# The first eight output chunks of the input projection are summed token chunk by token chunk, beside a modulation that is made column by column

### What is the reference?

```python
mod = jax.nn.silu(c) @ ada_w + ada_b            # 1024 x 6144
shift1, scale1, gate1, shift2, scale2, gate2 = jnp.split(mod[:, None, :], 6, axis=-1)
h = rmsnorm(x, norm1_w) * (1 + scale1) + shift1
proj = h @ w_in                                 # gq, gk, gv, gz, ..., nq, kc, vc, ...
qkv = jax.nn.silu(causal_dwconv(jnp.concatenate([gq, gk, gv], axis=-1), gdn_conv_w))
...                                             # gated delta rule, sparse attention
x = x + gate1 * (mixed.astype(x.dtype) @ w_out)
h2 = rmsnorm(x, norm2_w) * (1 + scale2) + shift2
```

### Which lines change?

A `wk` tile holds one input chunk for all of the first eight output chunks (`gq` and `gk`): tile c needs only chunk c of `h`. The `ada1` tiles are laid out anew, two for each chunk c (shift and scale), each with all of the sum for 128 columns. The stream brings two `ada1` tiles and one `wk` tile for each chunk, then the other sixteen `win` tiles. The eight output chunks are summed side by side in four banks, zeroed first by matmuls of zeros, and drained two banks by DVE and two by ACT. The convolution of the first eight chunks comes beside output chunks 8 to 13, two a step. The `ada` tiles of gate1 come beside chunks 9 to 12; those of shift2 and scale2 come among the levels. Nothing is left out of the computation; the number of tiles and of their products is unchanged.

```diff
+FRONT = KC
...
-STREAM = [("ada1", 16), ("win", 4)] + [("ada2", 1), ("win", 1)] * 8
-STREAM += [("ada2", 2), ("win", 1), ("ada2", 2), ("win", 1), ("ada2", 2), ("win", 1), ("ada2", 2), ("win", 5), ("tok", 2), ("win", 1), ("cmp", 8)]
-STREAM += [("ada2", 2), ("win", 1), ("ada2", 2), ("win", 1), ("ada2", 2), ("win", 1), ("ada2", 2), ("wout", 8), ("up", 2), ("ada2", 8), ("up", 2 * FC - 2), ("down", FC), ("rkmk", 2), ("qq", 8), ("rg", 8), ("rkmk", 6)]
+FRONT = KC
+STREAM = [("ada1", 2), ("wk", 1)] * KC + [("win", 4)] + [("ada2", 2), ("win", 1)] * 4 + [("win", 4), ("tok", 2), ("win", 1), ("cmp", 8)]
+STREAM += [("win", 2), ("ada2", 8), ("win", 1), ("ada2", 8), ("wout", 8), ("up", 2), ("ada2", 8), ("up", 2 * FC - 2), ("down", FC), ("rkmk", 2), ("qq", 8), ("rg", 8), ("rkmk", 6)]
...
+            def ada_columns(c):
+
+                for i in range(2):
+                    g = T["ada1"][2 * c + i]
+                    wait_loaded(pe, g)
+                    for k in range(KC):
+                        last = pe.matmul(ps[group(k % GROUPS), 5 + c % 2, i * P:(i + 1) * P], csl[:, k:k + 1].to_broadcast([P, OWN]), tile(g)[:, k * P:(k + 1) * P],
+                                         start=k < GROUPS, stop=k >= GROUPS, skip_group_check=True)
+                    last.then_inc(ada_used, 1)
+
+            def columns_summed(c):
+                pe.wait_ge(S("ada_kept"), c + 1)
+                for i in range(2):
+                    last = pe.matmul(ps[:, 7, 2 * c + i:2 * c + i + 1], modr[:, c % 2, i * P:(i + 1) * P], block_of[:, 0:1], start=True, stop=True)
+                last.then_inc(S("mod_summed"), 1)
+
+            def front_products(c, first, stop=FRONT):
+                g = T["wk"][c]
+                if first == 0:
+                    pe.wait_ge(S("h_lo"), c + 1)
+                    pe.wait_ge(lo_made, nth(g))
+                for i in range(first, stop):
+                    last = products(pe, g, ps[:, i // 2, (i % 2) * SEQ:(i % 2 + 1) * SEQ], slice(i * P, (i + 1) * P), hhi[:, c, :], hlo[:, c, :], False, False)
+                    if c == KC - 1 and i % 2 and i < FRONT - 1:
+                        last.then_inc(S("front_bank"), 1)
+                if stop == FRONT:
+                    last.then_inc(tile_used, 1)
+
+            pe.wait_ge(S("zeros_made"), 1)
+            for b in range(FRONT // 2):
+                pe.matmul(ps[:, b, :], hlo[:, 6, 0:P], hlo[:, 6:8, :].rearrange("p a b -> p (a b)"), start=True, stop=False, skip_group_check=True)
             pe.wait_ge(S("c_silu"), 1)
-            for n in range(2):
-                for k in range(KC):
-                    ada_product(KC * n + k, ps[:, 1 + n, 0:QW])
-                mod_sum(n, ps[:, 3, KC * n:KC * (n + 1)], modr[:, n, :])
+            ada_columns(0)
+            columns_summed(0)
+            ada_columns(1)
+            columns_summed(1)
+            for c in range(KC - 3):
+                front_products(c, 0, 4)
+                ada_columns(c + 2)
+                front_products(c, 4)
+                columns_summed(c + 2)
+            front_products(KC - 3, 0)
+            ada_columns(KC - 1)
+            front_products(KC - 2, 0, 2)
+            columns_summed(KC - 1)
+            front_products(KC - 2, 2)
+            front_products(KC - 1, 0)
...
             def win(j):
-                win_products(j)
-                if 1 <= j <= 8:
-                    ada_early(2 * KC + j - 1, 1)
-                if 10 <= j <= 13:
-                    ada_early(3 * KC + 2 * (j - 10), 2)
-                if j == 3:
+                win_products(j - FRONT)
+                if j == 9:
                     small_products()
-                if j == 8:
+                if 9 <= j <= 12:
+                    for r in range(2 * (j - 9), 2 * (j - 8)):
+                        ada_product(2 * KC + r, ps[:, 5, 0:QW])
+                if j == 13:
                     decay_sums()
-                if j == 15:
-                    pe.wait_ge(S("ada_kept"), 4)
-                    for n in (2, 3):
-                        mod_sum(n, ps[:, 5, KC * (n - 2):KC * (n - 1)], modr[:, n % 2, :])
+                if j == 14:
+                    mod_sum(KC + 1, ps[:, 5, 0:KC], modr[:, 0, :])
...
-            ada_late(4 * KC + 4, 2)
+            ada_late(3 * KC, 4)
...
+            ada_late(3 * KC + 4, 4)
             scores_compressed()
-            ada_late(4 * KC + 6, 2)
+            ada_late(4 * KC, 4)
             level_x(5)
             win(23)
+            ada_late(4 * KC + 4, 4)
...
+            def front_kept(b):
+
+                if b < FRONT // 2 - 1:
+                    act.wait_ge(S("front_bank"), b + 1)
+                else:
+                    act.wait_ge(tile_used, nth(T["wk"][-1]))
+                for i in range(2):
+                    j = 2 * b + i
+                    act.activation(cv[:, j, :], ps[:, b, i * SEQ:(i + 1) * SEQ], ACT.Identity, scale=prm[:, 32 + 4 * j + 3:32 + 4 * j + 4])
+                act.activation(proj[:, 2 * b:2 * b + 2, :].rearrange("p a b -> p (a b)"), bank(b), ACT.Copy).then_inc(S("front_late"), 1)
+
+            for c in range(KC):
+                norm_hi(0, c)
+                split_hi(act, SPLITS[c + 1])
+            split_hi(act, SPLITS[KC + 1])
+            h_made(0)
+            front_kept(2)
...
+            def columns_kept(c):
+                dve.wait_ge(ada_used, 2 * c + 2)
+                dve.tensor_copy(modr[:, c % 2, :], ps[:, 5 + c % 2, 0:QW]).then_inc(S("ada_kept"), 1)
+
+            def chunk_factors(c):
+                dve.wait_ge(S("mod_summed"), c + 1)
+                dve.tensor_tensor(shifts[:, 0, c:c + 1], ps[:, 7, 2 * c:2 * c + 1], prm[:, 104 + c:105 + c], add)
+                link(dve.scalar_tensor_tensor(gains[:, 0, c:c + 1], ps[:, 7, 2 * c + 1:2 * c + 2], gains[:, 1, c:c + 1], prm[:, c:c + 1], add, mul))
+
+            def chunk_normed(c):
+                dve.scalar_tensor_tensor(tmp[:, c, :], x[:, c, :], gains[:, 0, c:c + 1], rs[:, 0, :], mul, mul).then_inc(S("norm_scaled"), 1)
+                dve.wait_ge(S("h_hi"), c + 1)
+                dve.scalar_tensor_tensor(hlo[:, c, :], tmp[:, c, :], shifts[:, 0, c:c + 1], hhi[:, c, :].bitcast(f32), add, sub).then_inc(S("h_lo"), 1)
+
+            columns_kept(0)
+            chunk_factors(0)
+            columns_kept(1)
+            split_lo(dve, T["wk"][0])
+            dve.wait_ge(S("norm_root"), 1)
+            chunk_normed(0)
+            for c in range(1, KC):
+                split_lo(dve, T["wk"][c])
+                chunk_factors(c)
+                chunk_normed(c)
+                if c < KC - 1:
+                    columns_kept(c + 1)
+
+            def front_kept(b):
+                dve.wait_ge(S("front_bank"), b + 1)
+                for i in range(2):
+                    j = 2 * b + i
+                    dve.tensor_scalar(cv[:, j, :], ps[:, b, i * SEQ:(i + 1) * SEQ], prm[:, 32 + 4 * j + 3:32 + 4 * j + 4], None, mul)
+                link(dve.tensor_copy(flat(proj[:, 2 * b:2 * b + 2, :]), bank(b)))
+
+            for b in range(2):
+                split_lo(dve, T["win"][b])
+                front_kept(b)
...
             def win(j):
+                split_lo(dve, ahead(T["win"][j - FRONT]))
+                if j == 11:
+                    z_made()
+                if j == 13:
+                    row_kept(2, modr[:, 0, :], ps[:, 5, 0:QW])
+                    decay_made()
+                if j <= 13:
+                    conv(2 * (j - FRONT))
+                    conv(2 * (j - FRONT) + 1)
                 if j == 14:
-                    row_kept(3, modr[:, 1, :], ps[:, 5, QW:2 * QW])
-                split_lo(dve, ahead(T["win"][j]))
-                if 1 <= j <= CONV:
-                    conv(j - 1)
-                if j == 5:
-                    z_made()
-                if j == 7:
-                    decay_made()
-                if j == 9:
-                    row_kept(2, modr[:, 0, :], ps[:, 5, 0:QW])
-                if j == 10:
+                    sums_kept()
+                if j == 15:
+                    mod_kept(2, KC + 1, ps[:, 5, 0:KC])
                     differences()
-                if j == 12:
-                    decays()
-                if j == 15:
                     identities()
-                if j == 16:
-                    dve.wait_ge(S("mod_summed"), 4)
-                    dve.tensor_tensor(mod[:, 2 * KC:4 * KC], ps[:, 5, 0:2 * KC], prm[:, 104 + 2 * KC:104 + 4 * KC], add).then_inc(S("mod_kept"), 2)
                 if j == 17:
                     heads_scaled()
+                    decays()
                 if j == 19:
...
+    ada1 = g["ada_w"][:, :2 * D].reshape(KC, P, 2, KC, P).transpose(3, 2, 1, 0, 4).reshape(2 * KC, P, TILE)
...
+        "ada1": ada1, "ada2": ada[RAW1:], "wk": np.concatenate([gq, gk], 1), "win": _chunks(np.concatenate([gv, nq, ks, kw, kc, vc, gz], 1)),
```

(158 more changed lines are left out.)

### What did one profiled run look like?

How to read it: one execution, slowest core, us unless ns; L and a number is a source line. 1 busy time by engine, 2 the same in 40 slices (tenths; PEclk the granted TensorE clock), 3 DMA queues, 4 the chain that set the end, 5 groups by cost and what they waited for, 6 DMA issues and landing times.

```text
span 692.9 us, 12574 instructions; the slowest of 8 cores (684.0 to 692.9 us)
## 1 busy us (share of the span) xinstructions
PE 560.0 (81%) x5303; PEld 460.0 (66%) x5303; DVE 378.2 (55%) x657; ACT 309.3 (45%) x545; POOL 77.7 (11%) x91
## 2 busy tenths in 40 slices
PE   4659999998898899999999999989999755000656
PEld 3249898877876798999999899977977421000111
DVE  0065655476546548888888744457515127896000
ACT  3045457645237537666666633355432011696000
POOL 0010000000000000000000020010000006778700
PEclk9658999999889999999999999999999985555556
DMA  8998769437420399985665387764999999999995
GB/s 256 333 308 233 208 201 302 149 109 246 174 92 1 121 311 334 318 292 178 218 184 181 93 272 263 275 181 111 326 296 345 323 312 305 321 325 298 322 320 200
DMA packets 46281, 166.99 MB, mean 241 GB/s; under 512 B 5432, under 2 KB 5744, under 8 KB 46096
## 3 DMA queue, kind: packets, MB, share of 16 engines
q1 hardware_dynamic: 36000, 130.57, 58.7%
q0 software_dynamic: 10224, 35.60, 16.2%
HBM read 166.01 MB, written 0.14 MB: 240 GB/s over the span
## 4 chain that ended last, share of the span: by engine, by line
PE 62%; DMA 17%; DVE 7%; POOL 6%; ACT 4%; issue 3%; DVEq 0%; SPq 0%; ACTq 0%
PE ps L402 14%; PE ps L403 14%; PE ps L404 14%; DMA wrows<-in_v,idx 5%; DMA raw<-in_v,idx 4%; DMA late<-in_w_pq 3%; PE ps L935 3%; DMA raw<-in_w_ada 2%; PE ps L1003 2%; PE ps L535 2%; PE ps L562 2%; DMA raw<-in_w_win 2%; POOL more L527 2%; POOL wrows L527 2%; POOL raw L527 1%
## 5 line engine op out<-in xcount | busy, mean ns | idle before, releaser
L402 PE MATMUL ps<-hhi,whi 128*128 128x256 f32 x672 | 199.7, 297 | 9.0 <-DVE hlo L1521 5.9
L403 PE MATMUL ps<-hlo,whi 128*128 128x256 f32 x672 | 193.1, 287 | 0.0
L404 PE MATMUL ps<-hhi,wlo 128*128 128x256 f32 x672 | 192.9, 287 | 0.0
L402 PEld LDWEIGHTS ps<-hhi,whi 128*128 128x128 f32 x672 | 131.7, 196 | 17.4 <-issue 10.2
L403 PEld LDWEIGHTS ps<-hlo,whi 128*128 128x128 f32 x672 | 132.1, 197 | 0.6 <-issue 0.5
L404 PEld LDWEIGHTS ps<-hhi,wlo 128*128 128x128 f32 x672 | 131.9, 196 | 0.0
L397 DVE TENSOR_TENSOR wlo<-raw,whi 128x1024 fp32r<-128x1024 f32 x50 | 61.0, 1223 | 61.1 <-ACT whi L391 60.9
L397 DVE TENSOR_TENSOR wlo<-more,whi 128x1024 fp32r<-128x1024 f32 x45 | 54.9, 1223 | 29.6 <-ACT whi L391 29.6
L391 ACT ACTIVATE whi<-raw 128x1024 fp32r<-128x1024 f32 x50 | 52.7, 1056 | 38.2 <-DMA raw<-in_w_win 20.9
L391 ACT ACTIVATE whi<-more 128x1024 fp32r<-128x1024 f32 x45 | 47.4, 1053 | 25.7 <-PE ps L404 25.7
L1110 PE MATMUL ps<-wrows,wsel 128*32 128x256 f32 x64 | 6.9, 513 | 60.9 <-DVE wsel L2055 58.1
(11 more groups left out here) (465 smaller groups left out, 899.4 us busy)
## 6 DMA issues: line engine op xcount, KB each, us to landing
raw<-in_w_ada SPq DMA_DIRECT2D x36, 512.0 KB, 9.2
more<-in_w_up SPq DMA_DIRECT2D x28, 512.0 KB, 11.8
raw<-in_w_win SPq DMA_DIRECT2D x20, 512.0 KB, 8.9
raw<-in_w_up SPq DMA_DIRECT2D x14, 512.0 KB, 17.7
more<-in_w_down SPq DMA_DIRECT2D x12, 512.0 KB, 3.9
more<-in_w_ada SPq DMA_DIRECT2D x8, 512.0 KB, 11.1
late<-in_w_pq SPq DMA_DIRECT2D x8, 512.0 KB, 19.8
raw<-in_w_cmp SPq DMA_DIRECT2D x7, 512.0 KB, 4.2
```

The costliest lines, as they stand in the source:

```text
L402: pe.matmul(o, wh, bh, start=start, stop=False, skip_group_check=True)
L403: pe.matmul(o, wh, bl, start=False, stop=False, skip_group_check=True)
L404: return pe.matmul(o, wl, bh, start=False, stop=stop, skip_group_check=True)
```

### How long did it take before?

| what | value |
|---|---|
| time, median of 3 runs | 694.29 us (691.77 to 703.78) |
| the profiled execution | 694.71 us |
| its span on the slowest core | 692.9 us (cores: 684.0 to 692.9) |
| PE busy | 560.0 us (81%) |
| DVE busy | 378.2 us (55%) |
| ACT busy | 309.3 us (45%) |
| DMA, mean over the span | 241 GB/s |

### Did it help?

New time over old: 1.013, so slower.

The changed kernel took 703.73 us (median of 4 executions, 702.76 to 781.67) against 696.93 us before (median of 4, 691.77 to 703.78): ratio 1.013, 95% interval 1.0066 to 1.0195. It was slower, not 10 us faster, and lies above the range. All four executions of the changed kernel had such cores, in part too few to be left out. A later measurement gave 696.64 us (12 executions) against 696.39 us (26), ratio 0.9988 (0.9956 to 1.0021). So two things have to be explained: why not 10 us faster, and why the first measurement stood above even that.

What follows compares the result with a forecast made beforehand. The front was taken as bound by tile transfers at 333 GB/s, afterwards by PE. Its 18.7 us gain, less 4.76 for small products and 4.0 for seven `ada` tiles, leaves 10: 694.3 - 10 = 684 us, range 674 to 693.

Steps and rivals of the forecast that it cites:

- 10 us faster: Whole kernel: an earlier front of 18.7 us, less small products and seven more `ada` tiles, leaves 10 us, giving 684.
- the range: Whole kernel: predicted time between 674 and 693 us, around 684 us.
- The mark: Output chunk seven done, before the `ada` tile at 82.11 us; predicted to move from 82.7 to about 64 us.
- the first three steps: Front, each step two `ada1` and one `wk`: three at half clock take 21 us, five at the transfer's pace 23.5.
- little more is lost: Behind the mark: DVE's convolution, near 4.3 us a step against PE's 4.2, was to cost little beyond what is given back.
- the small products: PE work of 4.76 us that now comes after the mark and is given back from the front's gain.
- DVE's work per step: Convolution of twelve chunks in six steps: near 4.3 us a step on DVE against PE's 4.2.
- seven more modulation tiles: Seven more `ada` tiles on PE behind the mark, costing 4.0 us of the gain.
- the tiles among the levels to fill waits: Levels: modulation tiles placed there were to fill some of the waits; no separate size given.
- The way the prediction said it might fail: Clock low through the whole front, PE 7.1 us a step: front ends near 79, whole kernel 700 us.
- a gain at `wout` is kept: After the front, the rest of the kernel, transfers included, starts earlier by as much as was gained, 10 us.

### Why was the prediction wrong?

**Main cause.** The overlapped front gains what was hoped, and the rest of the change gives it all back. On undisturbed cores the inverse of the delta rule begins 12.7 us earlier (127.5 against 140.2 us, mean of the cores), and its levels last 12.3 us longer (102.1 against 89.8), so `wout` begins at 229.6 instead of 230.0 us and the kernel takes 696.64 against 696.39 us. With the overlap of the front undone and everything else kept, the inverse began at 140.4, the levels took 102.9, and the kernel 709.84 us: the new placing of the tiles among the levels costs about 13 us, and the overlap wins about 13. One execution of each was read; the same levels differed by 2.1 us between two of them.

**The 1.3% of the first measurement** (703.73 against 696.93 us, ratio 1.013) goes with clock on top of that. In its profiled execution core 1 was granted at most 0.81 from about 103 to 262 us, a level between 1.2 and 2.4 GHz, and took 701.5 us; core 3 had 1.00 over most of that time and took 683.0. Run again, the same kernel equalled the one before, which itself lost 10 us or more to such cores in three of 26 executions. Filling the early waits of the kernel before with extra matmuls raised the clock from 0.57 to 1.00 at 20 to 40 us (core 3) and left the time at 696.93 us; two of eleven executions lost more than 10 us to cores at a lower clock. So no run here supports the view that the denser start brings it on; why all four of the first executions had such cores stays open. The Trainium skill, "TensorE: Matmul & The Clock Gate", Part 1, tells of a peak-current limiter that takes a whole die to 13/16 of the clock. That is 0.8125, and the 0.81 here agrees; that it takes the die as a whole does not agree, for cores 0 and 1 had it while 2 and 3 of the same die held 1.00.

**The front: right in kind, sized too small.** The mark was the end of output chunk 7, at 82.7 us in the kernel before. I had it move to about 64 us, 18.7 earlier; it moved to about 58.9, 24 us earlier. I gave the first three steps half the clock and the other five the pace of the transfers; PE, busy 17.4 of 20 us, had 0.83 from 20 to 40 us and then 1.00, busy all 20 us from 40 to 60.

**The stage behind it: wrong that "little more is lost" than the small products' 4.8 us.** Between the end of chunk 7 and the sums over heads the lead shrank from 24 to 13 us, of which the small products explain 4.8. I compared DVE's work per step (4.3 us) with PE's (4.2), which was right on average, and did not follow the order within ACT. A table load and a SiLU of eight chunks (3.2 us) stood ahead of a split, DVE's decay factors behind the split, and PE idled 3.97 us and then took 6.7 us for sums that took 4.3 when the wait was gone. With that SiLU one step later, on top of the late tile below put earlier, the sums over heads began 5.7 us earlier than with that tile alone, and the kernel took 686.1 and 681.2 us in two undisturbed executions of five, with the kernel before at 693.7.

**The levels: the failed step.** I charged seven more modulation tiles behind the mark, 4.0 us, and expected the tiles among the levels to fill waits. There are sixteen modulation tiles among the levels now instead of eight, and the levels grew by 12.3 us. 3.8 of it, 4.8 us of the whole, is one tile: the tile of output chunk 23 stood in the stream behind modulation tiles whose slots came free late, ACT waited 14.61 us for it in order, and level 4's copies stood behind. Loaded two places earlier, the kernel took 691.81 us (0.9915 of the time before). Of the other 8.5 us little seems to be TensorE's work: with twelve of the sixteen tiles cut to a quarter of their matmuls on top of that, the levels took 96.7 instead of 98.3 us, within the scatter of the same levels, and the whole was not measurably faster (0.992 against 0.9915 of the time before). In that run PE waited 2.32, 0.67 and 1.16 us for those tiles' transfers; how the rest divides between such waits and the blocks of four tiles on the path of a level was not tried, and stays open.

**The way the prediction said it might fail** was a lower clock through the front, with 700 us. The first measurement came near that number by luck and another way: the front ran well, the levels took the gain back, and the clock fell later.

**Not contradicted:** that a gain at `wout` is kept. From there to the end it was 458.8 us before and 457.7 after, though there was hardly a gain to keep; in the execution traced with the tile and the SiLU both moved, `wout` began 8.7 us earlier than before and the mean of the cores ended 9.6 us earlier.

### What carries over to other kernels?

A lead won at the start is worth only what the in-order queues behind it let through: for each place where tiles are moved, follow which tile's slot frees which transfer, and what stands behind the instruction that waits for it. Ask of every split or copy on ACT what long activation or late tile stands ahead of it: here TensorE had the idle time, and what held it up stood in ACT's queue. And where a difference is near 1%, look at the granted clock of every core before explaining it: here the same kernel gave 1.013 and 0.9988.

### What did the runs show of the hardware?

- A granted clock of at most 0.81 for about 160 us (103 to 262) on cores 0 and 1, at 0.81 with PE busy 20 of 20 us from 120 to 140, beside 1.00 on cores 2 and 3 of the same die with PE busy 19.6 and 19.9. Executions without a trace show lower means over the launch (0.833 to 0.868) mostly on pairs of cores (4 and 5, 6 and 7), not in every execution of a kernel.
- Sixteen matmuls of 128x128 by 256, one behind each of the first sixteen tiles, raised the clock from 0.57 to 1.00 (core 3, 20 to 40 us) at no cost in time, and with no gain either (696.93 against 696.39 us).
